# A fused transformer layer in fp32: the token tile with the extra rows is searched first, and one gate product replaces two per expert tile

## The chip, the core and the metric

One core of a Trainium2 chip runs the whole layer as one program on five engines: TensorE (PE), VectorE (DVE), ScalarE (ACT), GpSimd (POOL) and SyncE (SP), the last of which issues most of the DMAs. The metric is device time in microseconds (us) of one execution. The kernel before takes 1413.74 us (median of three runs, 1413.1 to 1415.67).

## The reference

A layer over 512 tokens of width 1024: modulation, windowed and latent attention, and then the part that matters here, a feed-forward block that picks its experts from 16384 by product keys:

```python
s = jnp.einsum('thpd,hpnd->thpn', q, sub_keys)            # 8 heads, 2 halves, 128 keys
s_top, i_top = lax.top_k(s, K)                            # K = 16
cand = s_top[:, :, 0, :, None] + s_top[:, :, 1, None, :]  # K*K sums
best, bi = lax.top_k(cand, K)
ia, ib = bi // K, bi % K
e = take(i_top[:, :, 0], ia) * 128 + take(i_top[:, :, 1], ib)
g = softmax(best)
a = gelu(einsum('tkd,td->tk', u_table[e], x))             # 128 experts for each token
y = einsum('tk,tkd->td', g * a, v_table[e])
```

## The kernel before

The attention takes the first 332 us and is the same in both kernels. The feed-forward block treats its tokens in two ways. For 352 of them ("dense", `TD`) it multiplies with the whole tables: 128 tiles of `u_tiles` (loop `n` of 0 to 127, "U stage"), then 128 tiles of `v_tiles` ("V stage"). Each tile is 24 matmuls on PE (8 blocks of the contraction or the output, times three products of high and low parts: `dot`, lines 1329 to 1331, and `mix`, lines 1380 to 1382). The other 160 are served by gathered rows: token tile 3 (128 tokens, one a partition), and the last 32 tokens of token tile 2, the "extra" ones, each spread over four partitions. They need 128 + 32 = 160 gathers of 128 rows of `u_rows` in the U stage, each followed by one multiply-and-sum on DVE (`row_dot`, line 1754), and 160 gathers from `v_tiles` in the V stage.

In the U stage the other engines feed PE, tile by tile. SP loads `raw` (line 483). ACT rounds it to `hi` (line 866). POOL subtracts to get `lo` (`low_u`, line 583) and, behind that, issues gathers (line 596) into a ring of seven row buffers. ACT applies the gelu to the result (line 893) and sends it to DRAM (`gelus`). DVE searches the experts of the next token tile and does the row products in between.

What sets the order is a plan in tile numbers (lines 403 to 427). Search 0 is of token tile 3. Searches 1 to 3 take 17 tiles each and are followed by a "build" of a gate matrix, 8 tokens (two groups of four) an expert tile: DVE writes one-hot rows (`one_hot`, lines 1814 and 1816), ACT scales them by the weights (line 904), PE multiplies them (line 1340, 2 x 8 matmul records a tile), and ACT copies the sums to `stage` (line 910). Builds start at tiles 28, 61 and 94. The token tiles come in the order `TORD = (3, 0, 1, 2)`, so the third build has 96 tokens and ends at tile 106. The first two gate matrices go to DRAM (`send_gates`); the third stays in `stage`.

Row products: `FILL` = 9, 10, 10 within the searches, and 2, 2, 2, 3 in turn in the tiles of the builds, so that row 128 is used in tile 105. Then PE turns the extra tokens' values (`turn_tokens(y_tok, 2)`, before tile 107), and the 32 extra rows follow at two a tile, tiles 108 to 123. In five tiles of this tail (110, 113, ... 122: `own_low`) DVE makes `lo` instead of POOL. POOL issues gather g behind the `low_u` of the tile that is two after the tile where row g - 7 is used (`row_step`).

In the V stage, SP loads `raw`, one block of gates every fourth tile (`gate`, line 509) and the gelu values (`act_in`, line 511). DVE multiplies gates and gelu values in two pieces (`weigh`, lines 1870 and 1872: 256 columns with `gate`, 96 with `stage`), makes both low parts (lines 1876 and 1881) and adds the gathered rows (line 1894).

Of the kernel before, what the change touches and what calls it, by code (L numbers as in the profile page):

```python
# [5 lines left out]
F32 = mybir.dt.float32  # L6
F32R = mybir.dt.float32r
I32 = mybir.dt.int32
U32 = mybir.dt.uint32
# [29 lines left out]
TORD = (3, 0, 1, 2)  # L39
# [6 lines left out]
S0, SEARCH, BUILD, GP, GB = 11, 17, P // (2 * HB), 16, 4  # L46
# [13 lines left out]
def build(nc, xT, c, positions, position_cols, w_ada, b_ada, norm1_g, norm2_g, w_in, swa_q_norm, swa_k_norm,  # L60
# [3 lines left out]
    with ctx:  # L64
# [47 lines left out]
        def heads(tt):  # L112
# [20 lines left out]

        (stage,), at_c = region(at0, [("stage", [P, NT, P], F32)])
        assert at_c == at2
# [12 lines left out]
        (s, sv, six, sixf, best, bi, bia, qr, IJW, eW, eS, eR), at_t = region(at3, [  # L148
            ("s", [P, 2 * PH, NK], F32), ("sv", [P, 2, PH, KTOP], F32), ("six", [P, 2, PH, KTOP], U32),
            ("sixf", [P, 2, PH, KTOP], F32), ("best", [P, PH, KTOP], F32), ("bi", [P, PH, KTOP], U32),  # L150
            ("bia", [P, 2, PH, KTOP], U32), ("qr", [P, 2, PH, KTOP], F32), ("IJW", [P, 3, PH, KTOP], F32),
            ("eW", [P, PH, KTOP], F32), ("eS", [P, PH], F32), ("eR", [P, PH], F32)])
# [21 lines left out]
        gate, at5 = region(at3, [(f"gate{b}", [P, ND - 1, GB, P], F32) for b in range(2)])  # L174
        act_in, at5 = region(at5, [(f"act_in{b}", [P, TD], F32) for b in range(4)])
        cf, at5 = region(at5, [(f"cf{b}", [P, TD], F32) for b in range(2)])
        chi, at5 = region(at5, [(f"chi{b}", [P, TD], F32R) for b in range(4)])
        clo, at5 = region(at5, [(f"clo{b}", [P, TD], F32R) for b in range(4)])
        (y_tok,), at5 = region(at5, [("y_tok", [P, D], F32)])
# [4 lines left out]
        abf = ps[:, 1, 0:2 * SLOTS].rearrange("p (a h k) -> p a h k", a=2, h=PH)  # L184
        gates = nc.dram_tensor("gates", (ND - 1, P, NT, P), F32).ap()
# [100 lines left out]
        more_ready = sem("more_ready")  # L286
        more_out = sem("more_out")
# [115 lines left out]
        build_at = {p: S0 + (p - 1) * (SEARCH + BUILD) + SEARCH for p in range(1, TT)}  # L403
        search_at = {p: build_at[p] - SEARCH for p in range(1, TT)}
        search_at[0] = 0
        steps_of = {p: BUILD if p < TT - 1 else BUILD - XT // (2 * HB) for p in range(1, TT)}
        tail_at = build_at[TT - 1] + steps_of[TT - 1]
        building = {build_at[p] + i: (p, i) for p in range(1, TT) for i in range(steps_of[p])}

        FILL, PAUSES, LAST = {1: 9, 2: 10, 3: 10}, 15, NT - 4  # L410

        def products(i):
            return 3 if i % 4 == 3 else 2

        row_step = []
        for p in range(1, TT):
            row_step += [search_at[p] + 2 + j * PAUSES // FILL[p] for j in range(FILL[p])]
            row_step += [build_at[p] + i for i in range(steps_of[p]) for _ in range(products(i))]
# [1556 lines left out]
```

## Time and profile before

| | |
|---|---|
| runs | 1413.1, 1413.74, 1415.67 us |
| profiled execution: span, first to last instruction | 1406.0 us |
| median less span | 7.7 us |
| busy: PE, DVE, ACT, POOL | 1369.2, 1198.2, 709.0, 775.0 us |
| attention, up to the first U tile | 332.4 us |
| U stage up to the turn before tile 107 | 492.8 us |
| U stage, tiles 107 to 127 | 85.4 us |
| V stage | 491.9 us |

The page has no time of the profiled execution beside its span. A matmul overlaps its neighbours, so PE's pace is read from starts: 24 starts 0.16 us apart are one tile. Where a row of the profile names a releaser, that is the event that came last.

### The profile page before, as it was taken

The numbers are of one execution on the slowest core, as the hardware profiler recorded it, in microseconds if no ns is written. First come the engines' busy times: TensorE is split into PE (matmuls) and PEld (weight loads), VectorE is DVE, ScalarE is ACT, GpSimd is POOL, SyncE is SP. The second block draws the span as 40 slices with busy tenths as digits, with TensorE's granted clock in tenths as the row PEclk, the third lists the DMA queues.
The fourth block names the chain that finished last, engine by engine and source line by source line (L and its number), as shares of the span: only waits on it lengthen the run. The fifth ranks groups of instructions, "written<-read, shape, count | busy, mean of one in ns | idle before, by whom it ended". The sixth has DMA issues, their size and how long they took to land.

```text
span 1406.0 us, 23810 instructions
## 1 busy us (share of the span) xinstructions
PE 1369.2 (97%) x8569; PEld 1267.3 (90%) x8569; DVE 1198.2 (85%) x2667; ACT 709.0 (50%) x1325; POOL 775.0 (55%) x465
## 2 busy tenths in 40 slices
PE   6999889999999999999999999999999999999999
PEld 2465556889999999999999999899999999999999
DVE  5767878677999889899998866599999989999997
ACT  1245874334436884488637853443434334443442
POOL 0000000104698877788787878676756668567660
PEclk9999999999999999999999999999999999999999
DMA  9830101565699999999999999999999999999996
GB/s 353 318 118 0 61 1 61 177 242 196 212 315 347 332 339 371 413 363 323 352 408 357 340 346 408 395 363 402 395 393 402 386 372 402 399 399 397 402 400 224
DMA packets 158230, 438.83 MB, mean 312 GB/s; under 512 B 16608, under 2 KB 50720, under 8 KB 156832
## 3 DMA queue, kind: packets, MB, share of 16 engines
q1 hardware_dynamic: 91632, 244.55, 47.5%
q0 software_dynamic: 46080, 167.79, 30.9%
q10 hardware_dynamic: 20400, 24.95, 5.0%
q8 instruction: 69, 1.13, 0.3%
q14 instruction: 49, 0.40, 0.1%
HBM read 390.02 MB, written 47.22 MB: 311 GB/s over the span
## 4 chain that ended last, share of the span: by engine, by line
PE 72%; DVE 12%; DMA 7%; issue 4%; ACT 2%; POOL 1%; SPq 1%; DVEq 0%; ACTq 0%
PE ps L1329 11%; PE ps L1331 11%; PE ps L1330 11%; PE ps L1380 6%; PE ps L1381 6%; PE ps L1382 6%; PE ps L1340 6%; PE ps L1023 5%; DVE y_tok L1894 4%; DMA raw<-in_v_tiles 3%; DVE lo L1881 2%; DMA act_in<-gelus 2%; DMA qkc<-in_w_ada 1%; DVE cf L1870 1%; PE ps L1181 1%
## 5 line engine op out<-in xcount | busy, mean ns | idle before, releaser
L866 ACT ACTIVATE hi<-raw 128x1024 fp32r<-128x1024 f32 x256 | 270.7, 1058 | 211.3 <-DMA raw<-in_v_tiles 139.8
L583 POOL TENSOR_TENSOR lo<-raw,hi 128x1024 fp32r<-128x1024 f32 x123 | 297.2, 2418 | 143.0 <-ACT hi L866 142.3
L1329 PE MATMUL ps<-h2hi,hi 128*128 128x352 f32 x1024 | 335.3, 327 | 2.9 <-POOL lo L583 2.9
L1331 PE MATMUL ps<-h2hi,lo 128*128 128x352 f32 x1024 | 330.5, 323 | 0.0
L1330 PE MATMUL ps<-h2lo,hi 128*128 128x352 f32 x1024 | 330.4, 323 | 0.0
L1380 PE MATMUL ps<-chi,hi 128*128 128x352 f32 x1008 | 324.3, 322 | 0.1
L1381 PE MATMUL ps<-clo,hi 128*128 128x352 f32 x1008 | 324.2, 322 | 0.0
L1382 PE MATMUL ps<-chi,lo 128*128 128x352 f32 x1008 | 324.2, 322 | 0.0
L596 POOL DMA_INDIRECT row_res<-in_v_tiles,E x91 | 175.3, 1927 | 103.9 <-DVE y_tok L1894 70.5
L1329 PEld LDWEIGHTS ps<-h2hi,hi 128*128 128x128 f32 x1024 | 193.0, 189 | 4.9 <-POOL lo L583 4.6
L1330 PEld LDWEIGHTS ps<-h2lo,hi 128*128 128x128 f32 x1024 | 192.7, 188 | 0.0
L1331 PEld LDWEIGHTS ps<-h2hi,lo 128*128 128x128 f32 x1024 | 192.5, 188 | 0.0
L1380 PEld LDWEIGHTS ps<-chi,hi 128*128 128x128 f32 x1008 | 189.3, 188 | 0.4 <-DVE lo L1881 0.4
L1382 PEld LDWEIGHTS ps<-chi,lo 128*128 128x128 f32 x1008 | 189.4, 188 | 0.0
L1381 PEld LDWEIGHTS ps<-clo,hi 128*128 128x128 f32 x1008 | 189.3, 188 | 0.0
L1881 DVE TENSOR_TENSOR lo<-raw,hi 128x1024 fp32r<-128x1024 f32 x128 | 155.9, 1218 | 23.8 <-ACT hi L866 23.4
L596 POOL DMA_INDIRECT rows<-in_v_tiles,E x69 | 133.8, 1940 | 58.4 <-DVE y_tok L1894 45.1
L921 ACT ACTIVATE chi<-cf 128x352 fp32r<-128x352 f32 x128 | 63.5, 497 | 133.2 <-DVE cf L1872 127.3
L893 ACT ACTIVATE act_out<-ps 128x352 f32<-128x352 f32 x128 | 59.3, 463 | 133.7 <-PE ps L1331 119.0
L1754 DVE SCALAR_TENSOR_TENSOR row_res<-row_res,ps 128x1024 f32<-128x1024 f32 x91 | 108.4, 1214 | 14.5 <-DMA row_res<-in_u_rows,E 14.4
L904 ACT ACTIVATE ohW<-eqI,wS 128x128 f32<-128x128 f32 x352 | 107.4, 391 | 0.0
L596 POOL DMA_INDIRECT row_res<-in_u_rows,E x91 | 90.3, 993 | 20.0 <-issue 14.7
(311 smaller groups left out, 2161.9 us busy)
## 6 DMA issues: line engine op xcount, KB each, us to landing
raw<-in_u_tiles SPq DMA_DIRECT2D x128, 512.0 KB, 6.0
raw<-in_v_tiles SPq DMA_DIRECT2D x128, 512.0 KB, 7.8
gelus<-act_out ACTq DMA_DIRECT2D x128, 176.0 KB, 5.8
act_in<-gelus SPq DMA_DIRECT2D x128, 176.0 KB, 9.3
gates<-stage SPq DMA_DIRECT2D x32, 512.0 KB, 8.1
gate<-gates SPq DMA_DIRECT2D x32, 512.0 KB, 9.2
late<-in_w_ada SPq DMA_DIRECT2D x4, 2048.0 KB, 7.9
qkT<-in_w_ada SPq DMA_DIRECT2D x3, 2048.0 KB, 20.5
```

Source lines behind the costliest of these rows:

```text
L583: nc.gpsimd.tensor_tensor(lo[m % 3][:], raw[m % 3][:], hi[m % 3][:].bitcast(F32), ALU.subtract).then_inc(u_lo, 1)
L596: nc.gpsimd.indirect_dma_start(rows[g % NROWS], None, table, bass.IndirectOffsetOnAxis(ap=at, axis=0)).then_inc(row_in[g % NROWS], 16)
L866: nc.scalar.activation(hi[m % 3][:], raw[m % 3][:], ACT.Copy).then_inc(t_hi, 1)
L904: last = nc.scalar.activation(ohW[half][:, t, :], eqI[:, half, t, :], ACT.Copy, scale=wS[:, col:col + 1])
L1329: nc.tensor.matmul(out, hi[n % 3][:, cols], dense(h2hi, k), start=(k == 0), stop=False)
L1330: nc.tensor.matmul(out, hi[n % 3][:, cols], dense(h2lo, k), start=False, stop=False)
L1331: last = nc.tensor.matmul(out, lo[n % 3][:, cols], dense(h2hi, k), start=False, stop=(k == KD - 1))
L1380: nc.tensor.matmul(out, hi[m % 3][:, cols], chi[n % 4][:], start=(n == 0), stop=False)
L1381: nc.tensor.matmul(out, hi[m % 3][:, cols], clo[n % 4][:], start=False, stop=False)
L1382: last = nc.tensor.matmul(out, lo[m % 3][:, cols], chi[n % 4][:], start=False, stop=False)
L1754: nc.vector.scalar_tensor_tensor(out=row, in0=row, scalar=1.0, in1=x_tok, op0=ALU.mult, op1=ALU.mult, accum_out=aa[:, g:g + 1]).then_inc(r ...
L1881: tt_(lo[m % 3][:], raw[m % 3][:], hi[m % 3][:].bitcast(F32), ALU.subtract).then_inc(v_lo, 1)
```

## The change

`TORD` becomes (3, 2, 0, 1): the token tile with the extra tokens is searched and built first. Its build has 24 groups (12 tiles), and the other two have 32 each (16 tiles); builds now start at tiles 28, 57 and 90 and the third again ends at 106. The plan of the row products is written anew: 10, 12, 12 in the searches, and the 32 extra rows follow row 128 from tile 105 on, at one or two a tile up to tile 124. The turn of the extra tokens moves to tile 104. DVE makes `lo` in tiles 108, 111, ... 123. The resident gate matrix is now a full one of 128 tokens, and ACT copies it block by block into the buffer that the other two are loaded to, so that one product over 384 columns does the weighing. In the search, one operand of several DVE instructions moves from SBUF to PSUM.

```diff
-TORD = (3, 0, 1, 2)
+TORD = (3, 2, 0, 1)
...
-        gate, at5 = region(at3, [(f"gate{b}", [P, ND - 1, GB, P], F32) for b in range(2)])
+        gate, at5 = region(at3, [(f"gate{b}", [P, ND, GB, P], F32) for b in range(2)])
...
+        sixf = ps[:, 1, 0:2 * SLOTS].rearrange("p (a h k) -> p a h k", a=2, h=PH)
+        first_ps = ps[:, 2, 0:SLOTS].rearrange("p (h k) -> p h k", h=PH)
+        qr_ps, past_ps = (ps[:, 2, a * SLOTS:(a + 1) * SLOTS].rearrange("p (h k) -> p h k", h=PH) for a in (1, 2))
+        eR = ps[:, 2, 3 * SLOTS:3 * SLOTS + PH]
...
-        FILL, PAUSES, LAST = {1: 9, 2: 10, 3: 10}, 15, NT - 4
+        FILL, PAUSES, LAST = {1: 10, 2: 12, 3: 12}, 15, NT - 4
+        turn_at = build_at[TT - 1] + 14
...
+                if n == turn_at - 1:
+                    rows_at[n] = SLOTS - done
+                elif n == turn_at:
+                    rows_at[n] = 0
+                elif n in building:
+                    rows_at[n] = 3 if (n - build_at[p]) % 4 == 3 else 2
+                else:
+                    rows_at[n] = min(2 - (n - tail_at) % 2, SU - done)
...
-        own_low = [tail_at + 4 + 3 * j for j in range(5)]
+        own_low = list(range(tail_at + 2, NT - 4, 3))
...
-                    sp.dma_start(gate[b % 2][:], gates[:, :, n:n + GB, :].rearrange("a p i t -> p a i t")).then_inc(gate_in[b % 2], 16)
+                    for p in range(1, TT - 1):
+                        sp.dma_start(gate[b % 2][:, TORD[p], :, 0:stages[p].shape[2]], gates[p][:, n:n + GB, :]).then_inc(gate_in[b % 2], 16)
...
+            def copy_resident(b):
+                if b >= 2:
+                    act.wait_ge(c_mul, GB * (b - 1))
+                nc.scalar.activation(gate[b % 2][:, TORD[TT - 1], :, :], stage[:, b * GB:(b + 1) * GB, :], ACT.Copy).then_inc(resident, 1)
...
-                nc.vector.tensor_copy(sixf[:], six[:])
+                nc.vector.tensor_copy(sixf, six[:])
+                settled(nc.vector.tensor_copy(first_ps, sv[:, 0, :, :]))
...
-                if p == TT - 1:
-                    settled(expert_numbers())
...
+                    if n == build_at[1]:
+                        settled(expert_numbers())
+                        nc.vector.tensor_copy(Ef[:].bitcast(U32), Ef[:]).then_inc(more_ready, 1)
+                    if n + 1 in own_low:
+                        low_u(n + 1)
+                    if n == turn_at - 3:
+                        tt_(y_tok[:].rearrange("p (k t r) -> p k t r", k=KD, r=XR), gathered_more(h2hi).bitcast(F32),
+                            gathered_more(h2lo).bitcast(F32), ALU.add).then_inc(x_cols, 1)
+                    fill(rows_at[n])
...
-                tt_(c[:, 0:sent].rearrange("p (a t) -> p a t", t=P), a[:, 0:sent].rearrange("p (a t) -> p a t", t=P),
-                    gate[b % 2][:, :, r, :], ALU.mult)
-                tt_(c[:, sent:TD], a[:, sent:TD], stage[:, n, 0:TD - sent], ALU.mult).then_inc(c_mul, 1)
+                tt_(cf[n % 2][:].rearrange("p (a t) -> p a t", t=P), act_in[n % 4][:].rearrange("p (a t) -> p a t", t=P),
+                    gate[b % 2][:, :, r, :], ALU.mult).then_inc(c_mul, 1)
...
+            for b in range(4):
+                nc.vector.memset(act_in[b][:, TD:ND * P], 0.0)
+            for b in range(2):
+                last = nc.vector.memset(gate[b][:, ND - 1, :, P - XT:P], 0.0)
```

On POOL, at the end of the U stage (`lo` is `low_u`, `DMA` a gather), there stood before, from tile 123 on:

```order
L583 TENSOR_TENSOR lo_146<-raw_140,hi_143 128x1024
L596 DMA rows_151<-in_v_tiles,E 128x1024
L596 DMA rows_152<-in_v_tiles,E 128x1024
L583 TENSOR_TENSOR lo_147<-raw_141,hi_144 128x1024
L596 DMA rows_153<-in_v_tiles,E 128x1024
L596 DMA row_res_154<-in_v_tiles,E 128x1024
L583 TENSOR_TENSOR lo_148<-raw_142,hi_145 128x1024
L596 DMA row_res_155<-in_v_tiles,E 128x1024
L596 DMA row_res_156<-in_v_tiles,E 128x1024
L583 TENSOR_TENSOR lo_146<-raw_140,hi_143 128x1024
L583 TENSOR_TENSOR lo_147<-raw_141,hi_144 128x1024
```

and now, from tile 122 on (`lo` of tile 123 is DVE's):

```order
L612 TENSOR_TENSOR lo_148<-raw_142,hi_145 128x1024
L625 DMA row_res_156<-in_u_rows,E_135 128x1024
L625 DMA row_res_157<-in_v_tiles,E 128x1024
L625 DMA rows_151<-in_v_tiles,E 128x1024
L612 TENSOR_TENSOR lo_147<-raw_141,hi_144 128x1024
L625 DMA rows_152<-in_v_tiles,E 128x1024
L625 DMA rows_153<-in_v_tiles,E 128x1024
L612 TENSOR_TENSOR lo_148<-raw_142,hi_145 128x1024
L625 DMA row_res_154<-in_v_tiles,E 128x1024
L612 TENSOR_TENSOR lo_146<-raw_140,hi_143 128x1024
L625 DMA row_res_155<-in_v_tiles,E 128x1024
L625 DMA row_res_156<-in_v_tiles,E 128x1024
```

Two gathers behind each `lo` became two and one in turn, and a tile without a `lo` of POOL's stands closer to the end.

On DVE, around the sum that makes the extra tokens' values (`y_tok`), there stood before, behind the last one-hot rows of the third build:

```order
L1754 SCALAR_TENSOR_TENSOR row_res_157,aa<-row_res_157,ps 128x1024
L1754 SCALAR_TENSOR_TENSOR rows_151,aa<-rows_151,ps 128x1024
L1754 SCALAR_TENSOR_TENSOR rows_152,aa<-rows_152,ps 128x1024
L1898 TENSOR_TENSOR y_tok<-h2hi,h2lo 128x1024
L1754 SCALAR_TENSOR_TENSOR rows_153,aa<-rows_153,ps 128x1024
L1754 SCALAR_TENSOR_TENSOR row_res_154,aa<-row_res_154,ps 128x1024
L1904 TENSOR_TENSOR lo_148<-raw_142,hi_145 128x1024
```

and now, in tile 101, still within that build:

```order
L1864 TENSOR_TENSOR ohJ_128<-iota,ps 128x512
L1862 TENSOR_TENSOR eqI<-iota,ps 128x512
L1864 TENSOR_TENSOR ohJ_129<-iota,ps 128x512
L1912 TENSOR_TENSOR y_tok<-h2hi,h2lo 128x1024
L1796 SCALAR_TENSOR_TENSOR rows_153,aa<-rows_153,ps 128x1024
L1796 SCALAR_TENSOR_TENSOR row_res_154,aa<-row_res_154,ps 128x1024
L1796 SCALAR_TENSOR_TENSOR row_res_155,aa<-row_res_155,ps 128x1024
L1862 TENSOR_TENSOR eqI<-iota,ps 128x512
L1864 TENSOR_TENSOR ohJ_128<-iota,ps 128x512
```

The sum moved from behind the third build into a tile of it that has three row products.

On SP, in the V stage, the gate block of four tiles was one load before:

```order
L483 DMA raw_141<-in_v_tiles 128x1024
L509 DMA gate_160<-gates 128x2x512
L511 DMA act_in_161<-gelus 128x352
L483 DMA raw_142<-in_v_tiles 128x1024
L511 DMA act_in_162<-gelus 128x352
```

and is two loads now, the first in runs of 96 elements:

```order
L511 DMA raw_141<-in_v_tiles 128x1024
L538 DMA gate_160<-gates 128x4x96
L538 DMA gate_160<-gates 128x512
L540 DMA act_in_161<-gelus 128x352
L511 DMA raw_142<-in_v_tiles 128x1024
L540 DMA act_in_162<-gelus 128x352
```

One piece of 2048 bytes in a partition became four of 384.

## Rows read from the trace of the kernel before

**Rows 1.** First line of the page.

```profile
span 1406.0 us, 23810 instructions
```

**Rows 2.** By stretch: length, busy PE, PEld, DVE, ACT, POOL, clock, DMA, GB/s.

```profile
332.40:825.20 492.80, 492.80 (x3301) 492.64 (x3298) 449.49 (x1305) 324.03 (x669) 386.29 (x241) 1.00 0.94 339
825.20:910.60 85.40, 82.49 (x507) 80.63 (x506) 49.69 (x79) 32.14 (x43) 66.46 (x47) 1.00 1.02 396
910.60:1402.50 491.90, 491.84 (x3097) 491.38 (x3096) 462.99 (x671) 193.15 (x254) 302.54 (x153) 1.00 1.00 383
```

**Rows 3.** PE's instructions in order of time: start, length, line, operation.

```profile
825.22 0.41 PE L1329 MATMUL ps<-h2hi,hi 128*128 128x352 f32 x1
...
910.63 0.32 PE L1380 MATMUL ps<-chi,hi 128*128 128x352 f32 x1
```

**Rows 4.** PE's waits, 825.2 to 910.6: total, times, longest, us.

```profile
PE ps L1329 <- POOL lo L583: 2.9, 5, 0.7
```

**Rows 5.** POOL in order of time, late in the tail.

```profile
890.85 2.40 POOL L583 TENSOR_TENSOR lo<-raw,hi 128x1024 fp32r<-128x1024 f32 x1
893.41 0.95 POOL L596 DMA_INDIRECT rows<-in_v_tiles,E  x1 [0.16 <-issue]
894.66 0.94 POOL L596 DMA_INDIRECT row_res<-in_v_tiles,E  x1 [0.30 <-issue]
895.62 2.39 POOL L583 TENSOR_TENSOR lo<-raw,hi 128x1024 fp32r<-128x1024 f32 x1
```

**Rows 6.** Page, costliest groups: count, busy us, mean ns, idle before.

```profile
L866 ACT ACTIVATE hi<-raw 128x1024 fp32r<-128x1024 f32 x256 | 270.7, 1058 | 211.3 <-DMA raw<-in_v_tiles 139.8
L893 ACT ACTIVATE act_out<-ps 128x352 f32<-128x352 f32 x128 | 59.3, 463 | 133.7 <-PE ps L1331 119.0
L904 ACT ACTIVATE ohW<-eqI,wS 128x128 f32<-128x128 f32 x352 | 107.4, 391 | 0.0
```

**Rows 7.** DMA in two windows: in the second search (560 to 596), tail (825 to 910).

```profile
DMA packets 4914, 14.87 MB, mean 413 GB/s; under 512 B 534, under 2 KB 1686, under 8 KB 4911
...
DMA packets 11730, 33.70 MB, mean 397 GB/s; under 512 B 1279, under 2 KB 4384, under 8 KB 11722
```

**Rows 8.** DVE in order of time, one step of the second build.

```profile
607.70 0.69 DVE L1814 TENSOR_TENSOR eqI<-iota,ps 128x512 f32<-128x512 f32 x1 [0.75 <-PE ps L1340]
...
610.09 1.21 DVE L1754 SCALAR_TENSOR_TENSOR row_res<-row_res,ps 128x1024 f32<-128x1024 f32 x1
611.23 0.08 DVE L1754 DVE_READ_ACCUMULATOR row_res<-row_res,ps 128x1 f32 x1
...
613.32 0.69 DVE L1814 TENSOR_TENSOR eqI<-iota,ps 128x512 f32<-128x512 f32 x1 [0.86 <-PE ps L1340]
```

**Rows 9.** DVE in order of time: two instructions with both inputs in SBUF.

```profile
375.63 2.44 DVE L1823 SCALAR_TENSOR_TENSOR Ef<-IJW 128x128 f32<-128x128 f32 x1
...
820.75 1.23 DVE L1898 TENSOR_TENSOR y_tok<-h2hi,h2lo 128x1024 f32<-128x1024 f32 x1 [0.62 <-PE ps L1340]
```

**Rows 10.** DVE's groups in the search (332 to 911): count, busy us, mean ns.

```profile
L1778 DVE TENSOR_TENSOR cand<-sv 128x1024 f32<-128x1024 f32 x4 | 7.1, 1763 | 0.0
L1775 DVE CAST sixf<-six 128x256 f32<-128x256 uint32 x4 | 6.2, 1548 | 0.3 <-DVE six L1746 0.3
L1808 DVE TENSOR_TENSOR IJW<-eW,eR 128x128 f32<-128x128 f32 x3 | 4.0, 1323 | 0.0
```

**Rows 11.** A wait of DVE's, 332 to 825: total, times, longest, us.

```profile
DVE eS L1804 <- ACT eW L915: 4.6, 2, 2.4
```

**Rows 12.** DVE's weighing products in the V stage (880 to 1380).

```profile
L1870 DVE TENSOR_TENSOR cf<-act_in,gate 128x256 f32<-128x256 f32 x125 | 53.2, 425 | 0.2
L1872 DVE TENSOR_TENSOR cf<-act_in,stage 128x96 f32<-128x96 f32 x125 | 31.1, 249 | 0.0
```

**Rows 13.** DMA queues, 34.6 to 35.8: packets, MB, share of 16 engines.

```profile
q1 hardware_dynamic: 182, 0.37, 86.1%
q10 hardware_dynamic: 175, 0.07, 22.2%
```

## The prediction and its working

> **What bounds the kernel now.** The page's first line gives the span, 1406.0 us [rows 1]. The median of the runs, 1413.74, is 7.7 us more; that lies outside the first and last instruction and is carried over. I read the busy times by stretch next, because an average over the span says little here. In the U stage up to the turn before tile 107, PE is busy for 492.80 of 492.80 us, and in the V stage for 491.84 of 491.90 [rows 2]: PE waits for nobody there, at a granted clock of 1.00, so nothing that makes DVE, ACT or a transfer quicker in these two stretches can shorten them. The V stage is 128 tiles in 491.9 us, 3.843 us a tile, and this is PE's own pace. Only the stretch between them, tiles 107 to 127, has idle time: 82.49 busy of 85.40.
>
> PE's instructions in order of time give its true cost. The first matmul behind the turn starts at 825.22 and the first of the V stage at 910.63 [rows 3], 85.41 us for 21 tiles. At the pace they need 21 x 3.843 = 80.70. So 4.71 us are lost in this tail; the waits name POOL's `lo` for the 2.9 of them that show as idle [rows 4], and the rest is hidden since a matmul is drawn 0.32 us long though the next starts after 0.16 (3.843 / 24). In POOL's own order of time the reason is seen: `lo`, two gathers and the next `lo` 4.77 us later (890.85 to 895.62) with nothing but issue between [rows 5]. POOL needs 0.93 us more than PE's tile. That is the one thing there is to win: 4.71 us, 0.33%.
>
> **The change part by part.** *PE.* The same matmuls in number: 88 groups of gates before (16 + 16 + 12 tiles of two), 24 + 32 + 32 groups now; 128 tiles of each table; the turn of the extra tokens from tile 107 to 104. 0.
>
> *Row products and gathers.* 29 of the 32 extra rows stand in the tail now, spread over tiles 106 to 124 at two and one in turn, not 32 over 16 tiles at two. From the POOL rows, `lo` alone is 2.56 (890.85 to 893.41), a second gather 1.25, the last one 0.96; so `lo` and two gathers cost 4.77, `lo` and one 3.52, two without `lo` 2.21, one without 0.96. Six tiles from 108 on are 2.21 + 3.52 + 4.77 + 0.96 + 4.77 + 3.52 = 19.75 against PE's 23.06: POOL no longer bounds. Behind tile 123 no `lo` is DVE's; tiles 124 to 126 cost 4.77 + 3.52 + 4.77 = 13.06 against 11.53, 1.53 too much. That is covered by POOL's lead: ACT makes `hi` two tiles ahead, behind a gelu of 0.46, in 1.06 [rows 6], and `lo` is done 2.40 later, 3.9 of the 7.69 us before PE needs it, so 3.8 us of lead at most. Without that cover it costs 1.53. I take the whole 4.71 as won on POOL's side.
>
> What is late next is the transfers. The tail moved 33.70 MB; at the best rate that a busy stretch shows, 413 GB/s [rows 7], that is 81.6 us, 0.9 more than PE's 80.70. Some of it moves out: the extra rows begin at tile 105 and not 108. So 0 to 0.9 remains; I take 0.3, nearer to 0, because the rows of three tiles leave the stretch.
>
> *The third build.* The sum `y_tok` moves into tile 101, which has three row products. A step of DVE is 5.62 us from one wait for PE to the next (607.70 to 613.32), its one-hot rows 2.39, a row product 1.14 [rows 8]. Tile 101 then takes 2.39 + 1.23 + 3 x 1.14 = 7.04, 1.42 late. Queued behind are the one-hot rows of tile 102, on which ACT's eight scaled copies (0.39 each, 3.13) and PE wait. The second group has 5.62 less (0.60 + 3.13) = 1.9 of margin, 0.8 if ACT's `hi` stands in front. So 0 to 0.6 us. But the sum reads two tensors from SBUF. It took 1.23 at 820.75, and the same kind of instruction, eight times smaller, took 2.44 at 375.63 [rows 9], so it may cost up to 2.4 more: 0 to 3.0 in all. I take 0.3, by the row of the same sum.
> The Trainium skill ("SBUF — State Buffer", Who interferes with whom) says that a DVE instruction with two SBUF inputs is blocked by a GpSimd one that reads SBUF. The 2.44 agrees. By it the sum is caught whenever a `lo` runs, 2.4 of 5.62 us, for 1.2 on average: 0.5 us in place of my 0.3, and 1409.8 in the end.
>
> *Expert numbers of the extra tokens* move from behind the third search into tile 28: 0 to 2.4 us of DVE with two rows to follow, 4.69 us of work in a 5.62 us step; 0 to 1.0, taken 0 since the margin of 1.9 covers it.
>
> *The searches.* One, two and two more row products, 1.14 to 2.3 us each. Against that the sums that went from SBUF to PSUM: 1.76, 1.55 and 1.32 us [rows 10] for 1024, 256 and 128 columns, of which work, at the 0.68 us that 512 columns take in rows 8, is 1.36, 0.34 and 0.17; so 0 to 2.8 us less, with two small copies (0.17 each) more. A search ends between 2.2 us sooner and 2.6 us later; DVE waited for ACT's exponentials in two of the three, 4.6 us in all [rows 11], so 0 on PE's path, at most 2.6 for one search if that cover is gone.
>
> *The V stage.* One product of 384 columns takes the place of 0.425 (256) and 0.249 (96) [rows 12]: between 0.43 and 0.64, 0.04 to 0.25 less a tile, 5 to 31 us of DVE over the stage, which is busy for 463 of 492. PE did not wait for it: 0. ACT's 32 block copies, at most 1.06 each (a tile twice as wide), are 34 us on an engine that is busy for 193 of 492: 0. Six memsets stand where DVE next waits for ACT at the start of the stage: 0.
> The gate block now comes in 384-byte pieces. The nearest row is a window early on: 175 packets of 0.07 MB, 400 bytes each, with 22.2% of 16 engines in 1.2 us, 24.4 ns a packet, beside 2033-byte packets at 90.8 [rows 13]. Four pieces for one: 4 x 24.4 - 90.8 = 6.8 ns, times 32 x 128 / 16 = 1.7 us of the engines' time. At the most, if a piece costs what 2 KB do, 3 x 90.8 x 256 = 69.7. The stage moves 383 GB/s [rows 2] where 413 have been seen, 7% or 35.7 us of headroom. So 0 to 34; taken 0, by the 400-byte row.
>
> Sum: 1406.0 - 4.71 + 0.3 + 0.3 = 1401.9, and with the 7.7 around it 1409.6 us.
>
> **The rivals.** *The tail stays bound by transfers.* For it: the tail ran at 397 GB/s with DMA at 1.02 of the engines' time [rows 2, 7]. Against it: POOL, not a row in flight, was what PE's waits named, and rows are spread more thinly. If gathered rows and `raw` delay each other as before, 3 to 4.7 us of the loss stays: 1412.4 to 1414, say 1413.
>
> *New waits within the builds.* DVE's tiles 28 and 101, or a search that ends late. For it: DVE is busy for 449 of 493 us there and waits little. Against it: the margins above. Two of these at 1 to 1.5 us each: 1411.7 to 1413.
>
> *The V stage becomes bound by the gate pieces: slower.* It decides once a 384-byte piece costs (35.7 + 23.2) / 1024 = 57.5 ns; then each ns more costs 1.02 us. Half-way to the bound, 74 ns, that is 17 us: 1427, at the bound 1444. For it: the engines' time is already booked at 1.00 [rows 2]. Against it: the 24.4 ns, though from a short window with little else in flight, so 0.08 and not less.
> The Trainium skill ("DMA: Bandwidth & Descriptors", Specifications) says that below 512 bytes the DMA engine does a read-modify-write. No run here shows that cost under load; an estimate that doubles the 24.4 to 48.8 adds 26.7 us of the engines' time, three quarters of the headroom, so by the rule alone the time stays, and with a fifth more a piece it goes this rival's way.
>
> **How the numbers follow.** Forecast 0.62 (1408.7 to 1411.2), transfers 0.18, waits in the builds 0.12, slower 0.08. The range from 1408.4 to 1413.5 holds the forecast and most of the first two rivals. A measurement of this kernel can tell some 0.2%, 2.8 us, from no change, so faster means under 1410.9: nine tenths of the forecast, 0.56. Slower is the last rival, 0.08. The rest, 0.36, is within.
>
> **What would show it.** PE from the first matmul of tile 107 to that of the V stage: 81 us, not 85.4, with no wait for POOL's `lo`, and POOL idle between a gather and the next `lo`. No idle PE between tiles 101 and 105. The V stage at 492 us, `cf` one group near 0.57 us, 384-byte packets near 25 ns. I am wrong if the tail still takes 84, if PE waits for `ohW` or for the third search, or if the V stage is longer than 494.

## The result, and the profile of the changed kernel

The changed kernel is slower by half a per cent: 1418.29 us in the median of 6 runs (1415.34 to 1420.11) against 1413.69 for 6 runs of the kernel before (1412.79 to 1415.67). The ratio is 1.0048, 95% interval 1.0031 to 1.0066, clear of no change. A second set on another chip gave 1417.39 against 1411.16, ratio 1.0047 (1.0028 to 1.0066). I had forecast 1409.6.

The two tables are read one after the other, so the time is split there. By stretch, as in [rows 2]: length, busy PE, PEld, DVE, ACT, POOL, clock, DMA share, GB/s. The first stretch ends at the turn of the extra tokens (815.3 now), the second at the first matmul of the V stage (913.7).

```profile
335.00:815.30 480.30, 477.54 (x3187) 476.33 (x3186) 437.39 (x1307) 311.80 (x642) 375.65 (x237) 1.00 0.94 339
815.30:913.70 98.40, 97.70 (x619) 97.12 (x619) 55.20 (x91) 44.81 (x72) 73.31 (x50) 1.00 0.97 365
913.70:1410.00 496.30, 494.11 (x3094) 491.39 (x3094) 458.77 (x546) 207.13 (x284) 287.29 (x153) 1.00 1.01 375
```

Before, PE was idle in the tail alone [rows 2]. Now it is idle everywhere: 2.8 us in the builds, 0.7 in the tail, 2.2 in the V stage. From the first matmul of tile 107 to the first of the V stage it now takes 82.33 us, where it took 85.41 [rows 3]: 3.1 of the 4.71 were won. (A second profile of the kernel before took 83.49 there, so the loss itself varies.) POOL shows why, in order of time, late in the tail (start, length, line, operation):

```profile
882.30 2.44 POOL L612 TENSOR_TENSOR lo<-raw,hi 128x1024 fp32r<-128x1024 f32 x1
884.90 0.95 POOL L625 DMA_INDIRECT row_res<-in_u_rows,E  x1 [0.16 <-issue]
885.87 2.40 POOL L612 TENSOR_TENSOR lo<-raw,hi 128x1024 fp32r<-128x1024 f32 x1
888.43 0.95 POOL L625 DMA_INDIRECT row_res<-in_u_rows,E  x1 [0.16 <-issue]
889.69 1.18 POOL L625 DMA_INDIRECT row_res<-in_v_tiles,E  x1 [0.30 <-issue]
891.17 0.94 POOL L625 DMA_INDIRECT rows<-in_v_tiles,E  x1 [0.30 <-issue]
892.74 2.41 POOL L612 TENSOR_TENSOR lo<-raw,hi 128x1024 fp32r<-128x1024 f32 x1 [0.63 <-ACT hi L895]
```

After the second `lo` come gathers and then an idle 0.63 us for ACT: POOL waits for its input, where before it ran from one `lo` to the next without a pause [rows 5].

The builds took it back. From the first matmul of the table to that of tile 107 there are now 831.34 - 334.99 = 496.35 us, with the same matmuls; before it was 825.22 - 332.47 = 492.75. So 3.6 us are lost there, and the U stage as a whole is 578.7 against 578.2. PE's waits, in three windows (335 to 460, 700 to 745, tail), name three new places and two leftovers: what waited, for what, us in total, times, longest.

```profile
PE ps L1389 <- DVE IJW L1855: 0.7, 1, 0.7
PE ps L1382 <- issue: 0.6, 1, 0.6
...
PE ps L1382 <- issue: 1.4, 1, 1.4
...
PE ps L1370 <- DVE lo L1883: 0.4, 1, 0.4
PE ps L1370 <- POOL lo L612: 0.3, 1, 0.3
```

The first is the end of search 1 at tile 26, which has one more row product. The second, at 454 us, is behind tile 28. There DVE in order of time shows the expert numbers, and how late the one-hot rows of the next step are:

```profile
446.92 0.68 DVE L1864 TENSOR_TENSOR ohJ<-iota,ps 128x512 f32<-128x512 f32 x1
447.52 2.90 DVE L1871 SCALAR_TENSOR_TENSOR Ef<-IJW 128x128 f32<-128x128 f32 x1
450.45 0.23 DVE L1908 CAST Ef<-Ef 128x128 uint32<-128x128 f32 x1
450.59 1.21 DVE L1796 SCALAR_TENSOR_TENSOR row_res<-row_res,ps 128x1024 f32<-128x1024 f32 x1
...
452.87 0.68 DVE L1862 TENSOR_TENSOR eqI<-iota,ps 128x512 f32<-128x512 f32 x1
```

POOL ran two `lo` through just that time:

```profile
445.51 4.74 POOL L612 TENSOR_TENSOR lo<-raw,hi 128x1024 fp32r<-128x1024 f32 x2
```

The third, at 738 us, is the start of the third build. ACT in order of time has to make `hi` before the weighted one-hot rows of the step, and the tile lands late:

```profile
737.73 1.06 ACT L895 ACTIVATE hi<-raw 128x1024 fp32r<-128x1024 f32 x1 [2.74 <-DMA raw<-in_u_tiles]
738.70 2.43 ACT L934 ACTIVATE ohW<-eqI,wS 128x128 f32<-128x128 f32 x8
```

The third search now has twelve gathered rows in place of ten, each of 512 KB, beside the gate sends. In the 65 us that end with it, 14 gathers were issued where there were 12 before, and a tile took 7.8 us to land in the median where it took 6.8. That the two rows made the tile late is argued, not shown: the stretch as a whole moved no more than before (25.79 MB at 397 GB/s, against 26.01 at 400). For it speaks that in the five profiles with twelve rows in this search PE started the step 1.0 to 1.7 us late, and in the three with eleven (below) 0 to 0.5.

The V stage lost most: 496.4 us from its first matmul to the last turn of the sums, against 491.7. Its waits, of PE, ACT and DVE (the last two between 930 and 1390):

```profile
PE ps L1422 <- DVE lo L1937: 2.1, 5, 0.7
```

```profile
ACT hi L895 <- DMA raw<-in_v_tiles: 154.8, 89, 5.2
ACT chi L952 <- DVE cf L1927: 108.0, 82, 3.1
ACT hi L895 <- PE ps L1424: 1.9, 2, 1.4
```

```profile
DVE lo L1937 <- ACT hi L895: 25.3, 25, 2.7
```

Read from the bottom: DVE waits for `hi`, ACT's `hi` waits for the tile to land, and PE waits for DVE. The lines to look at are the first and the third of ACT. Where tiles are early, ACT's `hi` waits for PE to give a buffer free; here that is 1.9 us, and the wait for the transfer is 154.8. The same two lines of the kernel before, in the profile that I had read and in a second one:

```profile
ACT hi L866 <- DMA raw<-in_v_tiles: 137.1, 82, 4.3
...
ACT hi L866 <- PE ps L1382: 13.2, 15, 2.0
```

```profile
ACT hi L866 <- PE ps L1382: 139.0, 81, 2.4
...
ACT hi L866 <- DMA raw<-in_v_tiles: 59.1, 36, 3.7
```

PE waited for nobody in either. But in the first, `hi` waited for tiles almost as long as in the changed kernel: that stage already stood close to the limit of its transfers, and the 139.8 us in [rows 6] said so.

A last piece lies before the first table: it begins at 334.99 us, not 332.47, with nothing in the code of that stretch changed. It did not come back in the second profile (below).

### The profile page after: what moved, and what is told of

The parts are those of the page before. It is cut to its first block, busy times and chain, and to the rows that moved or that the text cites. A ratio compares the mean times of both kernels' runs of the same rounds, so it can differ in the third digit from the quotient of the medians.

```text
span 1413.7 us, 23794 instructions
## 1 busy us (share of the span) xinstructions
PE 1371.6 (97%) x8569; PEld 1268.5 (90%) x8569; DVE 1187.6 (84%) x2554; ACT 723.8 (51%) x1357; POOL 756.0 (53%) x464
## 4 chain that ended last, share of the span: by engine, by line
PE 52%; DVE 21%; DMA 15%; issue 7%; ACT 3%; POOL 1%; SPq 0%; DVEq 0%; ACTq 0%
DMA raw<-in_v_tiles 11%; PE ps L1370 10%; PE ps L1372 10%; PE ps L1371 10%; DVE y_tok L1950 6%; PE ps L1382 6%; DVE lo L1937 4%; PE ps L1064 3%; DMA qkT<-in_w_ada 3%; DVE cf L1927 3%; ACT hi L895 1%; DVE clo L1932 1%; PE ps L1222 1%; PE ps L1157 1%; DVE pb L1664 1%
## 5 line engine op out<-in xcount | busy, mean ns | idle before, releaser
L895 ACT ACTIVATE hi<-raw 128x1024 fp32r<-128x1024 f32 x256 | 270.5, 1057 | 214.9 <-DMA raw<-in_v_tiles 154.8
L625 POOL DMA_INDIRECT row_res<-in_v_tiles,E x91 | 162.5, 1785 | 113.5 <-DVE y_tok L1950 75.7
```

Of the source, the lines that this page charges most:

```text
L625: nc.gpsimd.indirect_dma_start(rows[g % NROWS], None, table, bass.IndirectOffsetOnAxis(ap=at, axis=0)).then_inc(row_in[g % NROWS], 16)
L895: nc.scalar.activation(hi[m % 3][:], raw[m % 3][:], ACT.Copy).then_inc(t_hi, 1)
```

## The experiments

Every ratio is against runs of the kernel before on the same chip. U is the time from the first matmul of the first table to that of the second, V from there to the last turn, both in the profiled execution.

| kernel | median us | before, same chip | ratio, 95% | U | V |
|---|---|---|---|---|---|
| before, first profile | 1413.69 | | | 578.2 | 491.7 |
| changed, first profile | 1418.29 | 1413.69 | 1.0048 (1.0031 to 1.0066) | 578.7 | 496.4 |
| before again | 1409.60 | 1410.32 | 0.9996 (0.9981 to 1.0011) | 577.4 | 491.4 |
| changed again | 1417.39 | 1411.16 | 1.0047 (1.0028 to 1.0066) | 578.6 | 498.2 |
| pieces of 512 bytes | 1421.19 | 1410.32 | 1.0075 (1.0049 to 1.0101) | 580.2 | 500.6 |
| other queue | 1415.93 | 1410.13 | 1.0046 (1.0023 to 1.0069) | 579.3 | 496.7 |
| one piece | 1413.19 | 1410.32 | 1.0015 (0.9994 to 1.0036) | 583.0 | 491.4 |
| before, one product | 1410.88 | 1410.32 | 0.9998 (0.9974 to 1.0022) | 579.4 | 496.4 |
| before, one product, again | 1409.83 | 1410.13 | 0.9994 (0.9967 to 1.0021) | 580.1 | 493.9 |
| before, two loads | 1408.03 | 1411.16 | 0.9981 (0.9961 to 1.0001) | 577.7 | 491.4 |
| before, four pieces | 1417.62 | 1411.16 | 1.0046 (1.0026 to 1.0067) | 578.0 | 497.7 |
| changed, U plan mended | 1412.79 | 1410.13 | 1.0025 (1.0005 to 1.0046) | 574.6 | 500.0 |
| mended (one piece and U plan) | 1404.04 | 1411.16 | 0.9955 (0.9931 to 0.9978) | 573.4 | 491.4 |
| mended, with 384-byte pieces | 1409.31 | 1409.68 | 1.0003 (0.9989 to 1.0016) | 574.0 | 491.6 |

My theory: the gate block of the 96-token tile, which arrives in 384-byte pieces, makes the V stage longer by some 5 us, and the waits of the U plan give back what the tail won. The rivals: the one product with ACT's copies is at fault; the second load on SP is; or the first profile of the kernel before was a lucky one. U and V are of one execution each, so where they and the ratio differ, the ratio decides. Edits are shown shortened (`...`).

**The kernel before, again.** No edit.

> The kernel before, unchanged, for a second profile and the spread of its stages. The first profile of it had a span of 1406.0 us (front 332.5, U stage 578.2, V stage 491.7), though the median of its runs, 1413.7, stands for a span near 1411.7 by the 2.0 us that lie around a span in the runs of the changed kernel. Theory (the gate pieces make the V stage longer): a V stage at 491 to 493 again, span 1406 to 1409 in front, tail loss 4 to 5 us between tiles 107 and 127. Rival (the first profile was a lucky one and the V stage of the kernel before is just as long): V stage 494 to 498 and a span of 1410 to 1413.

Its span is 1404.7 us, V 491.4. The stages stand, so the long V stage is no accident of the first profile. But my "7.7 us outside the span" falls: the profiled execution took 1406.57 with a span of 1404.7, 1.9 us more, and between 1.7 and 2.4 lay around the span in all the runs that show both. The other 5.8 were the difference between the profiled execution and the median one: the page that I read was of a short execution.

**Pieces of 512 bytes.** The rows of the 96-token tile are read on into the next row, 128 columns each, in all blocks but the last. The surplus columns meet zeros. The number of pieces stays, but each load grows from 192 to 256 KB.

```
+ wide = bass.AP(gates[p].tensor, n * w, [[NT * w, P], [w, GB], [1, P]])
- sp.dma_start(gate[b % 2][:, TORD[p], :, 0:w], gates[p][:, n:n + GB, :])...
+ sp.dma_start(gate[b % 2][:, TORD[p], :, :], wide)...
```

> The changed kernel with the gate rows of the tile of 96 tokens loaded as 512-byte pieces in place of 384 (each piece reads on into the next row; same number of pieces and of loads). Theory in its narrow form (pieces under 512 bytes hold up the others): V stage from 496.4 down to 492, median near 1414, 2048-byte packets back from 114 to about 88 ns. Theory in its wider form (the number of pieces costs): no gain, 1418 to 1419. Rivals (new waits in the U stage; one product and the copies on ACT): unchanged, 1418.

1421.19, and V 500.6 with nine waits for `lo` of 5.6 us together: not better, if anything worse. Going to 512 bytes alone gives nothing back. It doesn't settle whether a piece below 512 costs more: the run moves 2 MB more in the stage, which at the stage's 384 GB/s is some 5 us of transfers, by my estimate, and could hide a gain of that size.

**One piece.** The gates of that tile go to a buffer of their own, [P, 4, 96], so that a partition's 1536 bytes are one piece. Still two loads; the weighing is two products again.

```
+ (f"few{b}", [P, GB, P - XT], F32)
- sp.dma_start(gate[b % 2][:, TORD[p], :, 0:96], gates[1][:, n:n + GB, :])...
+ sp.dma_start(few[b % 2][:], gates[1][:, n:n + GB, :])...
```

> The changed kernel with the gates of the 96-token tile in a buffer of their own, loaded as one piece of 1536 bytes a partition in place of four of 384, still by two loads, and with two weighing products (256 and 96 columns) in place of one. Theory (gate pieces): V stage at 492 to 493, median 1413 to 1415. Rival (new waits in the U stage): unchanged at 1417 to 1419, V stage at 495 to 497. Rival (two loads in place of one on SP make raw late): V stage 495 to 497 too, with raw late by as much as now.

V is 491.4 and PE waits for nobody in it. The median is 1413.2, ratio 1.0015. The stage's loss is gone, by the pieces or by the product. ACT's copies are still in this kernel, so they are not what made the stage long. (Its profiled execution lost 2.7 us in one wait for a late tile at 849 us, and its first table began 3.7 us later than in the kernel before.)

**Before, one product.** The other half alone: the kernel before with one product of 384 columns and ACT's copies, its gate load left as it was.

```
- tt_(c[:, 0:sent].rearrange(...), a[:, 0:sent].rearrange(...), gate[b % 2][:, :, r, :], ALU.mult)
- tt_(c[:, sent:TD], a[:, sent:TD], stage[:, n, 0:TD - sent], ALU.mult).then_inc(c_mul, 1)
+ tt_(cf[n % 2][:].rearrange(...), act_in[n % 4][:].rearrange(...), gate[b % 2][:, :, r, :], ALU.mult).then_inc(c_mul, 1)
+ nc.scalar.activation(gate[b % 2][:, TORD[TT - 1], :, :], stage[:, b * GB:(b + 1) * GB, :], ACT.Copy)...
```

> The kernel before with one weighing product of 384 columns a tile and ACT's block copies of the extra rows' gates, and the gates of the other two token tiles still loaded by one transfer of 2048-byte pieces. Theory (gate pieces): within 1 us of the kernel before, 1413 to 1415, V stage as before. Rival (the product or the copies on ACT are late for the V stage): 1417 to 1419 and a V stage of 495 to 498.

> The kernel before with one weighing product and the copies by ACT, a second time, since its first profile had a V stage of 496.4 though its median was that of the kernel before. Theory (product and copies cost nothing; that execution was one of the longer ones): median within 2 us of the kernel before, V stage 491 to 493. Rival (they cost now and then): V stage 494 to 497 again, with PE waiting for DVE's low part, and a median 2 to 4 us over the kernel before.

The medians equal those of the kernel before twice (0.9998, 0.9994). Yet both profiles have a longer V stage (496.4, then 493.9) with waits for `lo`; both profiled executions, 1413.74 and 1411.14, took longer than the median of their runs. In both, ACT's `hi` waits for tiles as in the changed kernel (163.0 and 160.4 us, against 1.3 and 4.7 for PE). So the product costs nothing that the medians can tell, within some 0.3% either way, but I can't say that its share is zero.

**Two loads, and four pieces.** The kernel before with its gate block in two loads of 2048-byte pieces; then the same with the rows of the buffer 544 bytes apart, so that each load is four pieces of 512 bytes.

```
- sp.dma_start(gate[b % 2][:], gates[:, :, n:n + GB, :]...)...
+ for a in range(ND - 1): sp.dma_start(gate[b % 2][:, a], gates[a, :, n:n + GB, :])...
then: gate [P, ND - 1, GB, P + 8], filled in its columns 0:P
```

> The kernel before with its gate block loaded by two transfers, one for each token tile, each of 2048-byte pieces, in place of one. Theory (the number of pieces costs): as the kernel before within 1 us, V stage at 491 to 493. Rival (the second issue on SP makes raw late): V stage 494 to 497, 3 to 5 us over the kernel before.

> The same as the kernel with two loads, but the rows of the gate buffers stand 544 bytes apart, so that each load is four pieces of 512 bytes a partition in place of one of 2048: six pieces more for each block and partition than the kernel before, where the changed kernel has three more. Theory (the number of pieces costs): V stage 497 to 503 and 5 to 10 us over the kernel before, twice what the changed kernel's V stage lost. Rival (only pieces under 512 bytes cost, or neither): V stage 491 to 494.

Two loads cost nothing (0.9981), so SP's second issue is out. The four pieces, the only further difference, cost the whole: 1.0046, V 497.7. ACT's waits between 930 and 1390, with two loads and with four pieces:

```profile
ACT hi L867 <- PE ps L1383: 180.9, 102, 2.4
...
ACT hi L867 <- DMA raw<-in_v_tiles: 34.3, 19, 3.0
```

```profile
ACT hi L867 <- DMA raw<-in_v_tiles: 161.4, 94, 4.0
```

The same bytes, the same loads, and the stage changes from waiting for PE to waiting for transfers. So pieces of 512 bytes are enough to make the stage long. Twice the loss, as I had expected, didn't come: six more pieces for a block and partition, where the changed kernel has three, cost no more than those three. That a piece of 384 costs more than one of 512 would fit this too; no run separates the two.

**Other queue.** The changed kernel with the 384-byte pieces issued by ACT.

```
+ act.dma_start(gate[n // GB % 2][:, TORD[1], :, 0:96], gates[1][:, n + 8:n + 8 + GB, :])...
```

> The changed kernel with the 384-byte pieces issued from block 2 on by ACT into its own queue, in place of SP's queue in which raw stands behind them. Theory A (the pieces cost time of the 16 engines, whatever the queue): V stage 495 to 499, as the changed kernel. Theory B (raw stands behind 512 small packets in the same queue): V stage 491 to 493 and the median 4 to 6 us under the changed kernel, 1411 to 1413.

V 496.7, ratio 1.0046: the queue is not it. The records give a hint on the mechanism and a limit to it. Between 20 and 480 us into the stage, the mean packet of the gate loads and its sum over 16 engines were: before, 7424 of 2048 bytes at 88 ns, 41 us; changed, 14848 of 384 at 23 ns and 3712 of 2048 at 114, 48 us; in the other queue the same at 24 and 86 ns, 42 us. So the 114 ns were the small pieces of the same queue, and V stayed long without them. What the gate loads gave back there, other packets took: the 4096-byte packets of `raw` took 173 ns in the mean (168 before and in the changed kernel), and all packets between 930 and 1390 us together 103.0% of the 16 engines' time, against 101.8% before and 103.3% in the changed kernel. Why those got slower stays open; what is shown is that tiles land later. Issues in the V stage, with KB and the median us to landing, of the changed kernel, then of the mended one:

```profile
raw<-in_v_tiles SPq DMA_DIRECT2D x118, 512.0 KB, 8.3
...
gate<-gates SPq DMA_DIRECT2D x29, 192.0 KB, 6.7
```

```profile
raw<-in_v_tiles SPq DMA_DIRECT2D x117, 512.0 KB, 7.4
...
few<-gates SPq DMA_DIRECT2D x28, 192.0 KB, 5.9
```

**The changed kernel, again.** No edit.

> The changed kernel, unchanged, beside the same runs of the kernel before as the next three: a second profile of its stages. Theory (gate pieces): V stage at 495 to 498 again, against 491.4 to 491.7 in both profiles of the kernel before, and 4 to 6 us over it in the medians. Rival for the 2.5 us in the stretch before the first table (the half-clock stretches of TensorE at 65 and 144 us are chance of the one execution): the stretch is back at 332.5. If they belong to the program: 335 again. U stage 578 to 580, with PE waiting at tiles 26, 28 and 91.

Its V stage is 498.2 us, the same three waits stand in the U stage, and the first table begins at 332.15: the 2.5 us ahead of it belong to the one execution and not to the program.

**The U plan mended.** Three edits of the changed kernel: 9, 13 and 11 row products in the searches, not 10, 12 and 12; the expert numbers in the second search, not in tile 28; the first four loads of the V stage two tiles apart, not together.

```
- FILL = {1: 10, 2: 12, 3: 12}
+ FILL = {1: 9, 2: 13, 3: 11}
- if n == build_at[1]: settled(expert_numbers()); ...
+ if p == 2 and pauses == 2: settled(expert_numbers()); ...
- if m == tail_at + 4: for n in range(4): load_weights(n)
+ if m in range(tail_at + 4, tail_at + 12, 2): load_weights((m - tail_at - 4) // 2)
```

> The changed kernel with the three edits of the U stage alone (searches of 9, 13 and 11 row products, the expert numbers of the extra tokens in the second search, the first loads of the V stage two tiles apart); the gate rows stay in 384-byte pieces and the product stays one. Both parts of the theory together: U stage 573 to 574 as in the mended kernel, V stage 495 to 498 as in the two profiles of the changed kernel, so the median near 1412 to 1413, 5 under the changed kernel and within 2 us of the kernel before. Rival (the V stage was long because of how the U stage ended, not because of the pieces): V stage 491 to 493 and the median near 1405 to 1407.

U is 574.6 us, V 500.0, the ratio 1.0025: in the profiles the U plan gave away 4.0 us, and mending it leaves the V stage long, so the V stage was not long because of how the U stage ended. The medians alone don't show the gain here (1.0047 and 1.0025, with intervals that overlap); between one piece and mended, the same three edits, they do (1.0015 and 0.9955).

**Mended: both.** The one piece and the U plan.

> The kernel of the one-piece experiment with the waits of the U stage taken out: 9, 13 and 11 row products in the three searches in place of 10, 12 and 12 (three in tile 103 in place of two), the expert numbers of the extra tokens in the second search in place of tile 28, and the four first loads of the V stage two tiles apart in place of together. Theory (the U plan gives back what the tail won): PE's waits at 443, 454 and 738 us and the one near 848 go, U stage 574 to 576 in place of 578.7, and the median 3 to 4 us under the one-piece kernel, 2 to 4 under the kernel before unless a half-clock stretch falls elsewhere. Rival (the waits move on to the next step, since transfers are at their limit): U stage 577 to 579 and the median within 1.5 us of the kernel before.

1404.04 us (1402.83 to 1409.28), ratio 0.9955: faster than the kernel before by 0.45%, and than the changed kernel by about 0.9%. That is more than the 2 to 4 us that I had expected. It is the best version here. By stretch, and ACT's waits in the V stage:

```profile
332.30:809.00 476.70, 476.70 (x3187) 476.38 (x3185) 437.76 (x1306) 311.74 (x642) 374.67 (x236) 1.00 0.94 340
809.00:905.70 96.70, 96.70 (x617) 96.68 (x617) 56.25 (x88) 45.02 (x72) 72.43 (x51) 1.00 0.99 379
905.70:1397.00 491.30, 491.30 (x3095) 491.16 (x3094) 463.85 (x671) 208.95 (x284) 290.33 (x153) 1.00 1.00 379
```

```profile
ACT hi L895 <- PE ps L1424: 121.9, 77, 2.4
ACT hi L895 <- DMA raw<-in_v_tiles: 67.2, 36, 3.7
```

PE is busy in every microsecond of the three stretches; tile 107 to the V stage takes 80.64 us, where 21 x 3.843 makes 80.70. The expert numbers took 0.64 us in the second search. Only the plan as a whole was run, so which of its edits took which wait away is read from their places, not measured one by one.

**Pieces alone.** The mended kernel with the rows of its small buffer 448 bytes apart, so that the load is four pieces of 384 again.

```
- (f"few{b}", [P, GB, P - XT], F32)
+ (f"few{b}", [P, GB, P - XT // 2], F32)...     filled in its columns 0:96
```

> The mended kernel (two weighing products, U plan mended) with nothing changed but that the rows of its 96-token gate buffer stand 448 bytes apart, so that the load is again four pieces of 384 bytes a partition in place of one of 1536. Theory (the pieces alone make the V stage longer): V stage 495 to 500 with PE waiting for DVE's low part, U stage 573 to 575, median 4 to 8 us over what the mended kernel had against the kernel before (0.9955): a ratio of 0.999 to 1.001. Rival (pieces and the one product together are needed): V stage 491 to 493 and a ratio of 0.995 to 0.997. Between them (V stage 493 to 495, ratio 0.997 to 0.999): each has a share.

The ratio goes from 0.9955 (0.9931 to 0.9978) to 1.0003 (0.9989 to 1.0016): the pieces alone, with two products, cost half a per cent. The V stage of the profile, 491.6, doesn't show it, against my expectation. The profiled execution was the shortest of twelve, 1404.03 where the median is 1409.31. What it shows is the margin: ACT waits for the transfer as in the changed kernel, and the stage got through.

```profile
ACT hi L895 <- DMA raw<-in_v_tiles: 156.1, 93, 3.5
...
ACT hi L895 <- PE ps L1424: 2.7, 5, 0.9
```

From the end of DVE's `lo` to PE's first matmul of the tile there are 2.5 us in the median tile here, 4.2 in the mended kernel, 1.5 and 1.7 in the two profiles of the changed one. In the kernel before they are 2.9 in the first profile and 4.2 in the second, with one product alone 2.4 and 2.0. What the one product adds to the pieces, the step from 1.0003 here to 1.0025 with the U plan mended, is not settled: the intervals overlap.

## Why the prediction was wrong

- **What could be won: right.** POOL's `lo` and gathers bound the tail, and 4.71 us is what stood there in the profile that I read. The mended kernel wins all of it. But the loss varies: by the same reckoning it is 2.8 in the second profile of the kernel before, 3.6 with two loads and 3.9 with four pieces, which have the same tail.
- **The transfers of the tail, 0.3: too small.** 1.6 of the 4.71 stayed in the changed kernel, 0.7 of it in two waits for `lo`; with the first V loads spread and the plan mended nothing stays.
- **Expert numbers in tile 28, "0 to 1.0, taken 0": mis-sized.** The instruction took 2.90 us, longer than the 2.44 that I had as its end, and two row products more made the step 0.9 us late (the two gaps at 454 and 456 us, less the usual 0.16 of a matmul each). My margin of 1.9 was not there. The Trainium skill ("SBUF — State Buffer", Who interferes with whom) says that a DVE instruction with two SBUF inputs contends with a GpSimd instruction that reads SBUF. The trace agrees: the 2.90 end 0.16 us after the second of two `lo`, the 2.44 of [rows 9] 0.15 after one, the 0.64 of the mended kernel 0.15 after one that was nearly done, and with no `lo` beside it the instruction took 0.28 (before, at 751 us).
- **The sum `y_tok` in tile 101, 0.3: no wait of DVE's, but one of POOL's.** I had looked for the wait on DVE alone. The sum began 0.11 us ahead of a `lo` and took its usual 1.22; the `lo` took 3.36, where others take 2.41. PE did not wait for it.

```profile
800.17 1.22 DVE L1912 TENSOR_TENSOR y_tok<-h2hi,h2lo 128x1024 f32<-128x1024 f32 x1
...
800.28 3.36 POOL L612 TENSOR_TENSOR lo<-raw,hi 128x1024 fp32r<-128x1024 f32 x1 [0.88 <-ACT hi L895]
```

- **The searches, "0 on PE's path": wrong for the first.** Search 1, with one more row product, ended late for PE by 0.7 us. In the second and third DVE had the slack that I gave them. (The "2.2 us sooner" of that paragraph doesn't follow from its terms, which give 1.3: 2.8 less 0.34 and 1.14.)
- **A wait that I didn't have:** the late tile at the third build, 1.4 us. I costed the two further row products of that search as DVE's time, and not as 1 MB more of transfers beside the gate sends. With the waits of tile 28 and of search 1, this is the rival of new waits within the builds, at 2 to 3 us: they came to 3.6 us in the first pair of profiles and 2.4 in the second.
- **The V stage, "0 to 34; taken 0": the step that failed, and the largest.** It took the pieces' cost from a 400-byte row, 1.7 us, and set it against a "headroom" of 413 over 383 GB/s. A 384-byte packet took 23 ns, near the 24.4 that I used, and still the stage is 4.6 to 6.7 us longer. That headroom was not there. ACT's `hi` waited 137.1 us for tiles in the very profile that I read, and DVE's `lo` was 2.9 us ahead of PE there, where it is 4.2 in the mended kernel. The 413 is the rate of another stretch, and no run shows that the V stage can move as much: it moved 391 between 930 and 1390 us before, and 384 in the changed kernel, where PE waited for it. Nor do the counts of small packets tell the two stretches apart: 1686 of 4914 are under 2 KB in that one [rows 7], 21808 of 63969 in the V stage before, a third in both; the changed V stage has 37242 of 75515, a half. The rows that spoke against me were DMA at 1.00 of the engines' time [rows 2], which I named and gave 0.08, and the 139.8 of [rows 6], which I didn't use. The point at which that rival decides, 57.5 ns a piece, was wrong with the headroom that it was worked out from; its mechanism was right, its size (17 us) about three times too large.
- The Trainium skill ("DMA: Bandwidth & Descriptors", Specifications) puts the least transfer for full rate at 512 bytes. Pieces of 512 cost here too (two loads against four pieces, 0.65%), so the loss needs no piece below that; whether one of 384 costs more than one of 512 is open.
- **One product and ACT's copies, 0:** the copies are cleared, since the mended kernel has them and a V stage of 491.4. The product is not refuted, and not settled below some 0.3%.
- **The 7.7 us outside the span:** wrong, about 2. It did no harm to the difference, but it hid that the profile was of a short execution, which is where a stage at its limit looks free of waits.

The sum with what the runs showed, profile against profile: U +0.5 (tail -3.1, builds +3.6), V +4.6, the stretch ahead +2.5 by chance: 7.6 of the 7.7 between the spans of 1413.7 and 1406.0. The second pair, in the order U, V, ahead: +1.2, +6.7 and -0.1, the 7.8 between 1412.5 and 1404.7. The medians differ by 4.6 and 6.2. Of the 6.7 of the second V stage, some 1.7 are a stretch at the lower clock (last section).

## What to carry to other kernels

Where DMA is busy for all of a stage, count packets, not only bytes: look at whether the engine ahead waits for the consumer to free its buffer or for the transfer to land, and treat the second as no headroom, even where the consumer itself never waits. When instructions are moved off one tile, follow what each of them reads from (two SBUF operands beside POOL, which can delay either engine) and what each row costs in transfers at its new place. And compare the profiled execution with the median before trusting a stage that shows no wait.

## What the runs showed of the hardware that was not expected

- Splitting the same bytes into four pieces of 512 in place of one of 2048 (and with them the spacing of the rows in the buffer, nothing else) cost 0.65% of the whole kernel (1.0046 against 0.9981), though a 512-byte packet is recorded at only 28 ns and a 2048-byte one at 87.
- Between a `lo` of POOL and a DVE instruction with both inputs in SBUF, the one that began second waited. In fourteen profiles, wherever a `lo` had begun 0.07 us or more ahead and still ran, the instruction for the expert numbers ended 0.15 to 0.16 us after it (or after the next `lo`, right behind it) and took 0.63 to 3.56 us by that. Where the two began within 0.01 us of each other, it took 0.29 and the `lo` 2.54 or 2.55, not 2.41. Alone it took 0.28.
- The same program met TensorE's lower clock at different places. Two executions of the changed kernel, over the same stretch of the program; columns as above, the clock third from the end. PE was busy for 5.54 of 7.6 us in both. Then the clock was 0.50 (1.2 GHz) for 3.4 us in the first, and stayed at 1.00 (2.4 GHz) in the second.

```profile
136.00:143.60 7.60, 5.54 (x31) 3.06 (x30) 3.08 (x14) 4.80 (x9) 0.00 (x0) 1.00 0.00 0
143.60:147.00 3.40, 3.40 (x17) 3.24 (x17) 0.65 (x3) 2.86 (x8) 0.00 (x0) 0.50 0.00 0
```

```profile
134.20:141.80 7.60, 5.54 (x32) 3.11 (x31) 3.08 (x14) 4.85 (x9) 0.00 (x0) 1.00 0.00 0
141.80:145.20 3.40, 2.99 (x24) 2.12 (x22) 0.72 (x4) 3.40 (x10) 0.00 (x0) 1.00 0.00 0
```

  The first table began between 331.5 and 336.1 us over the fourteen profiles, with the code ahead of it the same.
- A late tile may cost twice; that the wait made the clock fall is read from their order alone. In the second profile of the changed kernel PE stood nearly idle for 2.3 us in the V stage, and 0.9 us later the clock fell for 3.4:

```profile
1199.60:1201.90 2.30, 0.41 (x4) 0.11 (x2) 1.34 (x2) 1.59 (x3) 0.65 (x1) 1.00 1.04 389
1201.90:1202.80 0.90, 0.90 (x6) 0.90 (x7) 0.90 (x1) 0.78 (x1) 0.00 (x0) 0.98 1.06 412
1202.80:1206.20 3.40, 3.40 (x13) 3.40 (x12) 3.40 (x6) 1.97 (x3) 0.98 (x1) 0.50 1.04 371
```

  In those 3.4 us PE issued 13 matmuls, 0.29 us apart, where 3.8 us at full clock right behind them held 25, 0.16 apart: some 1.7 us lost to the clock on top of the wait.
